# First down projection with the weights stationary, in tiles of 128 output columns

## The diff under test

The down weights of the first block are laid out so that one slab holds 16 blocks of 128 x 128, tile after tile of 128 output columns, 22 blocks for each. TensorE takes block after block: the high weights meet the inner values' high and low parts of all 194 tokens (388 columns), the low weights the high parts (194 columns). x is added by one product with the identity per tile. ScalarE copies the low half of a finished tile, VectorE sums the halves, and TensorE transposes the tile for M and for E into the banks in which the sums lay before. M's norm follows behind the last tile, with filler products (`keep_warm`) before and after the transposes of x.

```diff
-        first_o_hi, first_o_lo = (nc.alloc_sbuf_tensor_at(f"first_o_{part}", [P, FT, WIN], F32R, offset=at + i * first_size)
-                                  for i, part in enumerate(("hi", "lo")))
+        first_o = nc.alloc_sbuf_tensor_at("first_o", [P, FT, 2, WIN], F32R, offset=at)
+        first_o_hi, first_o_lo = first_o[:, :, 0, :], first_o[:, :, 1, :]
...
+        TILE_BANKS, BLOCKS = (0, 1), SLAB // P
+        def last_slab_of(d):
+            return FIRST["down", 0, 0] + (FT * (d + 1) - 1) // BLOCKS
+        FIRST_BEFORE_TURN, FIRST_IDLE_BANK = 22, 0
...                                                              ScalarE, first_ffn
+                for d in range(DT):
+                    split_to(last_slab_of(d) + 2)
+                    act.wait_ge(tile_done, d + 1)
+                    if d >= 2:
+                        act.wait_ge(tile_whole, d - 1)
+                    nc.scalar.activation(wide_low[:, d % 2, 0, :], bank[TILE_BANKS[d % 2]][:, WIN:2 * WIN],
+                                         ACT.Copy).then_inc(tile_copied, 1)
...                                                              VectorE, first_ffn
+                for d in range(DT):
+                    split_to(last_slab_of(d) + 2)
+                    dve.wait_ge(tile_copied, d + 1)
+                    if d >= 2:
+                        dve.wait_ge(tile_turned, d - 1)
+                    nc.vector.tensor_tensor(wide[:, d % 2, 0, :], bank[TILE_BANKS[d % 2]][:, 0:WIN], wide_low[:, d % 2, 0, :],
+                                            ALU.add).then_inc(tile_whole, 1)
...                                                              VectorE, norm
-                    dve.wait_ge(slab_used, last + 1)
+                    dve.wait_ge(early_summed, 1)
...                                                              TensorE
             def first_down():
-                n0, banks, slabs = FIRST["down", 0, 0], FIRST_DOWN_BANKS, FT // 2
-                for d in range(slabs - AHEAD):
-                    pe.wait_ge(wide_lo, 2 * d + 2)
-                    out_slab(n0 + d, d, slabs, banks, "EM", first_parts)
...
-                for d in range(slabs - AHEAD, slabs):
-                    pe.wait_ge(wide_lo, 2 * d + 2)
-                    out_slab(n0 + d, d, slabs, banks, "M", first_parts, main_summed if d == slabs - 1 else None)
-                for d in range(slabs - AHEAD, slabs):
-                    out_slab(n0 + d, d, slabs, banks, "E", first_parts)
-                    if d == slabs - 2:
-                        turn_x("M", 0, FIRST_X_BANKS)
+                n0 = FIRST["down", 0, 0]
+                def turn_tile(d):
+                    pe.wait_ge(tile_whole, d + 1)
+                    h, c = d // PER, slice((d % PER) * P, (d % PER + 1) * P)
+                    for g, signal in (("M", half_summed if d == PER - 1 else main_summed), ("E", early_summed)):
+                        last = nc.tensor.transpose(bank[FIRST_DOWN_BANKS[g][h]][0:TOK[g], c],
+                                                   wide[:, d % 2, 0, AT[g]:AT[g] + TOK[g]], ident)
...
+                pe.wait_ge(ident_ready, 1)
+                pe.wait_ge(wide_summed, 2 * FT - 2)
+                for b in range(DT * FT):
+                    d, k = divmod(b, FT)
+                    n, c = n0 + b // BLOCKS, slice(b % BLOCKS * P, (b % BLOCKS + 1) * P)
+                    out = bank[TILE_BANKS[d % 2]]
+                    if b % BLOCKS == 0:
+                        pe.wait_ge(lo_ready, n + 1)
+                    if k == 0:
+                        if d >= 2:
+                            pe.wait_ge(tile_whole, d - 1)
+                        nc.tensor.matmul(out[:, 0:2 * WIN], ident_r[:, :], x_parts[:, d, :, :].rearrange("p s t -> p (s t)"),
+                                         start=True, stop=False)
+                    if d == 0:
+                        pe.wait_ge(wide_lo, k + 1)
+                    nc.tensor.matmul(out[:, 0:2 * WIN], w_hi[:, n % RING, c], first_o[:, k, :, :].rearrange("p s t -> p (s t)"),
+                                     start=False, stop=False)
+                    last = nc.tensor.matmul(out[:, 0:WIN], w_lo[SLOT[n]][:, c], first_o_hi[:, k, :], start=False, stop=k == FT - 1)
...
+                    if d > 0 and k == 5:
+                        turn_tile(d - 1)
+                turn_tile(DT - 1)
+                pe.wait_ge(p_hi_ready, 1)
+                keep_warm(FIRST_BEFORE_TURN, FIRST_IDLE_BANK)
+                turn_x("M", 0, FIRST_X_BANKS)
+                keep_warm(AFTER_TURN, FIRST_IDLE_BANK)
...                                                              the stream of weights, on the host
+            if (layer, half) == (0, 0):
+                tiled = wd[layer, half].reshape(FT, P, DT, P).transpose(1, 2, 0, 3)
+                stream.append(tiled.reshape(P, FT // 2, SLAB).transpose(1, 0, 2))
```

More of the change, by code:

```diff
@@ L250, in build_program @@
         inner_hi, inner_lo = sem("inner_hi"), sem("inner_lo")
+        tile_done, tile_copied, tile_whole, tile_turned = (sem(n) for n in ("tile_done", "tile_copied", "tile_whole",
+                                                                           "tile_turned"))
+        early_summed = sem("early_summed")
         half_summed, main_summed = sem("half_summed"), sem("main_summed")
@@ L300, in build_program @@
         PT_BANKS, PV_BANK, MIX_BANK, SGUT_BANK = {"E": (0, 2), "M": (4, 6)}, 0, 1, 2
-        AHEAD = 2
+        TILE_BANKS, BLOCKS = (0, 1), SLAB // P
+        def last_slab_of(d):
+            return FIRST["down", 0, 0] + (FT * (d + 1) - 1) // BLOCKS
         X_OF = {(0, 0): 1, (0, 1): 2, (0, 2): 3, ("ple", 0): 4, (1, 0): 5, (1, 1): 6, (1, 2): 7,
@@ L350, in inner_quad @@
             return buf[:, h * PER:(h + 1) * PER, :]
-        def first_parts(k, g):
-            return cols(first_o_hi, k, g), cols(first_o_lo, k, g)
         def main_parts(k, g):
@@ L1311, in first_down @@
             def first_down():
-                n0, banks, slabs = FIRST["down", 0, 0], FIRST_DOWN_BANKS, FT // 2
-                for d in range(slabs - AHEAD):
-                    pe.wait_ge(wide_lo, 2 * d + 2)
-                    out_slab(n0 + d, d, slabs, banks, "EM", first_parts)
-                    if d == 0:
-                        pe.wait_ge(ident_ready, 1)
-                        add_x(banks, "EM")
-                for d in range(slabs - AHEAD, slabs):
-                    pe.wait_ge(wide_lo, 2 * d + 2)
-                    out_slab(n0 + d, d, slabs, banks, "M", first_parts, main_summed if d == slabs - 1 else None)
@@ L1324, in first_down @@
-                for d in range(slabs - AHEAD, slabs):
-                    out_slab(n0 + d, d, slabs, banks, "E", first_parts)
-                    if d == slabs - 2:
-                        turn_x("M", 0, FIRST_X_BANKS)
+                n0 = FIRST["down", 0, 0]
[5 more added lines that the diff above has]
+                                                   wide[:, d % 2, 0, AT[g]:AT[g] + TOK[g]], ident)
+                        if d == DT - 1 or (d == PER - 1 and g == "M"):
+                            last.then_inc(signal, 1)
+                        elif g == "E":
+                            last.then_inc(tile_turned, 1)
@@ new lines, in first_down @@
+                pe.wait_ge(ident_ready, 1)
[11 more added lines that the diff above has]
+                                         start=True, stop=False)
+                    if d == 0:
+                        pe.wait_ge(wide_lo, k + 1)
+                    nc.tensor.matmul(out[:, 0:2 * WIN], w_hi[:, n % RING, c], first_o[:, k, :, :].rearrange("p s t -> p (s t)"),
+                                     start=False, stop=False)
+                    last = nc.tensor.matmul(out[:, 0:WIN], w_lo[SLOT[n]][:, c], first_o_hi[:, k, :], start=False, stop=k == FT - 1)
+                    if k == FT - 1:
+                        last.then_inc(tile_done, 1)
+                        if b % BLOCKS == BLOCKS - 1:
+                            pe.wait_ge(tile_done, d + 1)
+                            pe.sem_inc(slab_used, 1)
+                    elif b % BLOCKS == BLOCKS - 1:
+                        last.then_inc(slab_used, 1)
+                    if d > 0 and k == 5:
+                        turn_tile(d - 1)
@@ L1413, in packed_ffn, with keep_warm @@
                         turn_inner(FJOBS - 1)
-            def keep_warm(products):
+            def keep_warm(products, b=IDLE_BANK):
                 for _ in range(products):
-                    nc.tensor.matmul(bank[IDLE_BANK][:, 0:DEPTH * PLE_T * MAIN], ident_r[:, :], p_hi[:, :], start=True, stop=True)
+                    nc.tensor.matmul(bank[b][:, 0:DEPTH * PLE_T * MAIN], ident_r[:, :], p_hi[:, :], start=True, stop=True)
             def turn_x(g, i, banks):
@@ L1649 @@
                 stream.append(slabs(np.concatenate([wg[layer, half][:, c:c + width], wu[layer, half][:, c:c + width]], 1)))
-            stream.append(slabs(wd[layer, half]))
```

(5 more changed lines are left out.)

## What the kernel has to compute

```python
def swiglu(x, w_gate, w_up, w_down):
    return (jax.nn.silu(x @ w_gate) * (x @ w_up)) @ w_down
...
for i in range(DEPTH):                                    # DEPTH = 2, D_MODEL = 1024, D_FF = 2816
    ff1 = swiglu(x, ffn_w_gate[i, 0], ffn_w_up[i, 0], ffn_w_down[i, 0])
    x = layer_norm(ALPHA * x + 0.5 * ff1, ln_g[i, 0], ln_b[i, 0])
    ...                                                   # mixer (attention and gating, or convolution), norm
    ff2 = swiglu(x, ffn_w_gate[i, 1], ffn_w_up[i, 1], ffn_w_down[i, 1])
    x = layer_norm(ALPHA * x + 0.5 * ff2, ln_g[i, 2], ln_b[i, 2])
    x = x + (p[i] @ ple_w_proj[i]) * jax.nn.sigmoid(x @ ple_w_gate[i])
```

## The kernel as it stood

| | |
|---|---|
| median of 3 runs | 619.96 us (619.4 to 620.12) |
| profiled execution, its own time | 619.38 us |
| its span in the profile, slowest core | 617.5 us (all cores 615.1 to 617.5) |
| PE, DVE, ACT busy share of the span | 94%, 80%, 68% |
| 118 to 184 us: PE, DVE, ACT busy | 66.0, 33.9, 27.4 us of 66 |
| 118 to 184 us: granted PE clock, DMA share, GB/s | 1.00, 0.53, 177 |
| 220 to 240 us: the same three | 0.91, 0.49, 174 |
| copy of one tile's low half (L511), its sum (L839), mean of one | 328 ns, 356 ns |
| rounding one slab (L456), low part of one slab (L768), mean of one | 1909 ns, 2287 ns |
| chain that ended last | PE 72%, DVE 17%, ACT 7%, DMA 1% |

### One profiled run, no edit

One profiled execution on the slowest core, in us unless ns is written; L12 is line 12 of the kernel. 1 busy time (PEld: TensorE's weight loads), 2 busy tenths in 40 slices (PEclk: granted clock), 3 DMA queues, 4 the chain that ended last, 5 costly groups with the idle time before them and its releaser, 6 DMA issues.

```text
span 617.5 us, 7735 instructions; the slowest of 8 cores (615.1 to 617.5 us)
## 1 busy us (share of the span) xinstructions
PE 580.2 (94%) x3021; PEld 414.2 (67%) x3021; DVE 493.2 (80%) x523; ACT 421.0 (68%) x481; POOL 7.5 (1%) x14
## 2 busy tenths in 40 slices
PE   2999999999999989999999999999999989788996
PEld 2999999977667757555665556566576665455663
DVE  3578777754367878898897888889878989999895
ACT  4665566543348767777775877777847669799874
POOL 1001000000000010000000000000000000000000
PEclk9999999999999998999999999999999999899998
DMA  8999999746559964999999999999999999999930
GB/s 245 325 292 334 341 338 325 248 142 205 177 171 309 320 211 174 299 326 342 340 342 342 314 334 341 341 338 335 322 341 338 337 345 327 332 343 337 341 132 17
DMA packets 27972, 180.07 MB, mean 292 GB/s; under 512 B 4893, under 2 KB 5215, under 8 KB 6561
## 3 DMA queue, kind: packets, MB, share of 16 engines
q1 hardware_dynamic: 27937, 179.59, 87.3%
HBM read 179.31 MB, written 0.26 MB: 291 GB/s over the span
## 4 chain that ended last, share of the span: by engine, by line
PE 72%; DVE 17%; ACT 7%; issue 2%; DMA 1%; SPq 0%; DVEq 0%; ACTq 0%
PE bank L1180 16%; PE bank L1181 16%; PE bank L1182 16%; DVE w_lo L768 12%; PE bank L1349 11%; PE bank L1351 5%; ACT w_hi L456 5%; PE bank L1418 2%; PE bank L1299 2%; DMA x<-xT 1%; PE bank L1247 1%; PE bank L1244 1%; PE bank L1215 1%; ACT L461 1%; PE bank L1457 0%
## 5 line engine op out<-in xcount | busy, mean ns | idle before, releaser
L768 DVE TENSOR_TENSOR w_lo<-raw,w_hi 128x2048 fp32r<-128x2048 f32 x167 | 377.8, 2287 | 57.1 <-ACT w_hi L456 56.3
L456 ACT ACTIVATE w_hi<-raw 128x2048 fp32r<-128x2048 f32 x167 | 314.2, 1909 | 42.5 <-PE bank L1182 39.4
L1349 PE MATMUL bank<-x_parts,w_hi 128*128 128x388 f32 x352 | 107.2, 374 | 11.9 <-DVE w_lo L773 11.2
L1180 PE MATMUL bank<-w_hi,x_parts 128*66 128x512 f32 (+3 forms) x288 | 112.4, 390 | 1.0 <-DVE w_lo L768 0.9
L1182 PE MATMUL bank<-w_hi,x_parts 128*66 128x512 f32 (+3 forms) x288 | 111.7, 388 | 0.0
L1181 PE MATMUL bank<-w_lo,x_parts 128*66 128x512 f32 (+3 forms) x288 | 111.6, 387 | 0.0
L1351 PE MATMUL bank<-x_parts,w_lo 128*128 128x194 f32 x352 | 91.0, 259 | 0.0
L1349 PEld LDWEIGHTS bank<-x_parts,w_hi 128*128 128x128 f32 x352 | 68.6, 195 | 12.4 <-issue 11.5
L1351 PEld LDWEIGHTS bank<-x_parts,w_lo 128*128 128x128 f32 x352 | 69.6, 198 | 0.0
L1180 PEld LDWEIGHTS bank<-w_hi,x_parts 128*66 128x66 f32 (+1 forms) x288 | 40.3, 140 | 25.5 <-DVE w_lo L768 2.1
L1182 PEld LDWEIGHTS bank<-w_hi,x_parts 128*66 128x66 f32 (+1 forms) x288 | 40.0, 139 | 25.2
(11 more groups left out here) (177 smaller groups left out, 567.1 us busy)
## 6 DMA issues: line engine op xcount, KB each, us to landing
raw<-weights SPq DMA_DIRECT2D x167, 1024.0 KB, 16.3
raw<-weights SPq DMA_DIRECT2D x4, 256.0 KB, 8.4
raw<-weights SPq DMA_DIRECT2D x2, 512.0 KB, 9.3
x<-xT SPq DMA_DIRECT2D x2, 388.0 KB, 6.5
sgu_gain<-sgu_gb SPq DMA_DIRECT2D x1, 512.0 KB
spatial_E<-sgu_wT SPq DMA_DIRECT2D x1, 264.0 KB
outT<-x SPq DMA_DIRECT2D x2, 128.0 KB, 2.0
spatial_M<-sgu_wT SPq DMA_DIRECT2D x1, 136.1 KB
```

What stands on the lines that cost most here:

```text
L456: nc.scalar.activation(w_hi[:, n % RING, :], raw[SLOT[n]][:, :], ACT.Copy).then_inc(hi_ready, 1)
L768: nc.vector.tensor_tensor(w_lo[SLOT[n]][:, :], raw[SLOT[n]][:, :], w_hi[:, s, :].bitcast(F32), ALU.subtract).then_inc(lo_ready, 1)
L1180: nc.tensor.matmul(out, a_hi, w_hi[:, n % RING, c], start=start, stop=False)
L1349: nc.tensor.matmul(bank[b][:, 0:2 * WIN], w_hi[:, f % RING, c], x_parts[:, k, :, :].rearrange("p s t -> p (s t)"), start=(k == 0), stop=False)
```

## A guess before measuring

TensorE was taken to bound the 64.5 us stage; products 51.5, identity products 1.6 and transposes 2.1 sum to 55.2 us, with 6.7 bare 61.9. The 2.6 us gained gives 617.4 us, range 615.0 to 620.3.

## Measured

Run time went down by 0.59%.

| | before | after |
|---|---|---|
| median | 619.99 us (6 runs) | 616.63 us (6 runs) |
| ratio, 95% interval | | 0.9941 (0.9922 to 0.9959) |
| span of the slowest core, all cores | 617.5 us (615.1 to 617.5) | 615.7 us (609.4 to 615.7) |
| stage: first product of down to the mixer's first, each core | 64.5 us | 60.6 us |
| from the mixer's first product to the end, median of 8 cores | 432.6 us | 432.6 us |

A forecast was written before the change was run, and what follows sets the result against it.

The forecast's parts named there:

- That TensorE bounds the stage, and its gain reaches the end: Old first down stage, 64.5 us: TensorE never idle, no transfer ends a wait, so the 2.6 us gained carries through.
- the early group's norm would come late for its transposes: Behind the bare gap: early norm late for its turn, part of the counter-case of some 4 us more.
- The products: 176 pairs at the 0.293 us of the up stage, 51.5 us: New down stage: 8 x 22 pairs of products, each priced at the first up stage's 0.293 us, 51.5 us.
- 16 transposes for 2.1 us: Turning finished tiles back: 16 transposes cost 2.1 us, from 1.04 us for eight of 128 columns.
- No waits between tiles: New down stage: weight parts, copy and sum are ready before each turn six pairs later, so TensorE never waits.
- The bare norm: 6.7 us: Behind the last tile: copy, sum, turn, statistics and norm stand uncovered for 6.7 us before the mixer.
- The neighbour's norm, 5.2 us: Term of the bare norm: the next norm, with the same fillers, takes 5.2 us from last product to next stage.
- the 0.3 us for the first half's statistics: Term of the bare norm: first half's statistics, now behind the last tile's copy, sum and turn, add 0.3 us.
- The other side: the clock falls in the gap, 4 us: Gap behind last tile lowers granted clock, early norm late: some 4 us more, 621.4 us; chance of slower 0.13.
- identity products: New down stage: 8 products adding x cost at most 0.2 us each, 1.6 us in all.

## Afterwards

### Why the prediction was right

The main cause of the measured 3.4 us: TensorE does the first down stage's products in 54.3 us in place of 64.5, and 6.25 us of copy, sum, turn and norm stand bare behind them where the norm was covered before. That is 60.6 against 64.5 us, shorter by 3.9 us on every core by the starts, and all of it reaches the end: behind the mixer's first product both kernels take 432.6 us in the median of the cores. The kernel's own gain, 2.5 to 4.8 us by its interval, holds the 3.9.

- **That TensorE bounds the stage, and its gain reaches the end.** Right. With the freed slots refilled two slabs later, TensorE's work untouched, the kernel kept its gain (ratio to before 0.9946 beside 0.9941). Earlier transfers are not the cause. That the early group's norm would come late for its transposes did not happen either: they start 5.5 us behind the mixer's first product before and 5.6 after.
- **The products: 176 pairs at the 0.293 us of the up stage, 51.5 us.** Right, and slightly high (176 x 0.293 is 51.6); in the new stage a pair starts every 0.289 us. It held because the price was read from a stage of the same form. Had it been worked out from moving columns it would have missed: the columns fall from 264 x 512 = 135,168 to 176 x 582 = 102,432, by 24%, the time of the products by 16% (264 x 0.230 = 60.7 us to 176 x 0.289 = 50.9 us). With the low product over 96 in place of 194 columns the pair stayed at 0.288 us. The likely reason, inferred from rows and not tested by a run, is that the short product doesn't cover the load of the next block of 128 columns, 0.11 us, so that its columns set nothing.
- **16 transposes for 2.1 us.** Too high. The first tile, which has no turn in it, takes 6.54 us and the later ones 6.73, so a turn of two transposes costs 0.19 us, and seven of them 1.3 us; the eighth lies in the bare way. The 1.04 us taken for eight transposes were the length of a row, which holds the last one's way through the engine; their starts are 0.11 us apart.
- **No waits between tiles.** Missed, by one: TensorE sits idle for 0.59 us before the first turn, and that tile takes 7.51 us in place of 6.73, 0.8 us more. VectorE was making the low parts of two slabs, for 4.4 us, and took the tile's sum only behind them. Later turns wait for nothing.
- **The bare norm: 6.7 us.** Measured 6.25. The neighbour's norm, 5.2 us, and 1.2 us for copy, sum and turn were the right terms; the 0.3 us for the first half's statistics did not come, as these began while TensorE still turned the last tile. What the lost cover costs was shown apart: the old stage with the early group first and the main norm bare had 5.5 us from its last product to the mixer's first and took 69.2 in place of 64.5 us, and the kernel 4.1 us more (ratio 1.0066).
- **The other side: the clock falls in the gap, 4 us.** It did not come, and the fillers are why. The granted clock stayed at 1.00 through the gap. With the fillers taken out, TensorE on the slowest core idled 0.82, 2.55 and 1.39 us in the gap, the granted clock fell to the lower of its two levels, 1.2 GHz in place of 2.4, and the mixer's products ran at it for 5.6 us. That core then took 3.2 us more to the end than cores of the changed kernel with the same later falls of the clock; on six others the low stretch lay partly in the gap and cost 1.5 to 1.8 us; the kernel's median was 1.1 us above that with the fillers. So the mechanism was real and of the size that was said, and the change itself holds what closes it. By the Trainium skill, "TensorE: Matmul & The Clock Gate", section "Part 1: The HAM clock gate", the throttled level is the engine's default and activity releases it; the run without fillers agrees, with products 0.43 us apart behind the gap and 0.23 us once released.

The gain was put 1.3 us too low in the stage (2.6 forecast, 3.9 measured): pairs and identity products were 0.8 us too high, transposes 0.8 and the bare norm 0.45, against 0.8 us of an unforeseen wait. That the forecast of 617.4 us stands only 0.8 us above the median owes something to luck, since the missed wait cancels a good part of the terms that were too high.

### What to carry to other kernels

When a stage is turned round, take the price of its new form from a stage of the same kernel that has that form already, and not from a count of columns: here the count promised 24% and the products gave 16%. If the price is to be lowered by a narrower load, ask first which product that load runs beside: halving one that lay beside a long product gained 3 ns of 289. Then ask what ran under the old order's last products; the cover lost was worth 4.7 us, more than the net gain. Where the slowest of eight cores sets the time, measure an early stage from its first product to the next stage's first on each core; it is steady to 0.1 us where the spans scatter by several. When comparing what comes behind it, compare cores whose granted clock fell equally often.

### What the runs showed of the hardware

- A pair of a 388-column product and a short one, each with its own stationary load, takes 0.286 to 0.289 us whether the short one moves 194 or 96 columns and loads 128 or 64. By the rate of the 512-column products (0.23 us each, 0.45 ns a column) the 388 columns are 0.174 us, which leaves about 0.11 us for the short product in every form. The block of 128 columns that is loaded for the next long product stayed as it was in all of them, and from the start of its load to the next load it is 0.108 us.
- With 128 moving columns the width of the load decides: products with the identity start 0.112 us apart with 128 stationary columns and 0.061 with 66. The Trainium skill, "TensorE: Matmul & The Clock Gate", section "LDWEIGHTS (loading the stationary operand)", puts a load at its columns divided by 1.2 GHz; worked out from that, an estimate is 107 ns for 128 columns and 55 for 66. The 0.112 and 0.108 us agree with the first; the 0.061 do not contradict the second, but the 128 moving columns (128 x 0.45 ns = 0.058 us) may set them. That this load is also what holds the pair at 0.286 us is inferred and not tested by a run.
- The filler products, 264 moving columns and a load of 128 each, take 0.120 us (22 in 2.65 us), near both their columns' time (264 x 0.45 ns = 0.119 us) and that load.
- What a stretch at the lower clock costs reached the end of this kernel: without fillers, 5.6 us of it behind the mixer's first product made that time 3.2 us longer, and 2.8 to 4.1 us of it made it 1.5 to 1.8 longer.
- Under 512 moving columns, 66 stationary columns cost as much as 128: the 512-column products of the main group started 0.23 us apart, and so did those of the early group. The old stage thus paid for the 66 main tokens as for 128; the new one moves just 194 columns. By this count of columns that is where stationary weights gained; no run separates it.
